# Expert output stores as two halves, and a bias table of 16 shifted copies loaded by GpSimd, in a one-core decoder-trunk kernel

### Which function is being tuned?

```python
def rel_bucket(dist):                       # 32 buckets of distance
    ...
s_own = einsum(q, k) * scale + bias_a[rel_bucket(dist_own)]        # attention scores, 16 heads in all

def block_ffn(args):                        # one expert: x is its tokens, D = 1024, hidden = 512
    hdn = jax.nn.silu(xb @ w_gate[e]) * (xb @ w_up[e])
    return hdn @ w_down[e]
...
return jnp.zeros_like(x2).at[tok_rows].add(yr * g_rows[:, None])   # each token adds its two experts
```

### What was edited?

Each expert's output is stored by two DMAs, one for each half of the partitions, each a plain 64 rows x 512 columns; every count of `st_y` and of the overflow path's `st` doubles. The DRAM table holds 16 shifted copies in place of 128. `BM` is loaded in eight DMAs of 16 partitions, each from a column offset smaller by 16. All bias loads leave ACT's program and go to POOL's, after its router loads, behind waits for the second block of attention input weights and for the table's stores. `SMASK` repeats the same four shifts for its eight sequences where it took them from different copies. The number of loads counted on `ld_bias` is now 17 in place of 10.

```diff
-    table_d = nc.dram_tensor("bias_table", [128, 17, TABLE_W], F32).ap()
+    SHIFTS = 16
+    N_BIAS = 128 // SHIFTS + 9
+    table_d = nc.dram_tensor("bias_table", [SHIFTS, 17, TABLE_W], F32).ap()
...
     def store_count(layer, e):
-        return 16 * (layer * (NE // NYO) + e // NYO + 1)
+        return 32 * (layer * (NE // NYO) + e // NYO + 1)
...
+        pitch = 17 * TABLE_W
+        pool.wait_ge(ld_win[1], 16)
+        pool.wait_ge(st_tab, 32)
+        for a in range(128 // SHIFTS):
+            rows = slice(SHIFTS * a, SHIFTS * (a + 1))
+            pool.dma_start(BM[rows], skew(DIST0 - 128 - SHIFTS * a, [[pitch - 1, SHIFTS], [TABLE_W, 17], [1, 256]])).then_inc(ld_bias, 16)
+        for q in range(4):
+            for g in range(2):
+                pool.dma_start(SBIAS[32 * q:32 * q + 32, g, :],
+                               skew(DIST0 - PAST + 8 * g * TABLE_W, [[TABLE_W, 8], [pitch - 1, 4], [1, NK_S]])).then_inc(ld_bias, 16)
+        pool.dma_start(SMASK[0:NS, :], skew(DIST0 - PAST + 16 * TABLE_W, [[0, 8], [pitch - 1, 4], [1, NK_S]])).then_inc(ld_bias, 16)
         pool.wait_ge(proj_evac, len(PROJ))
...
-                pool.wait_ge(ld_bias, 16 * 10)
+                pool.wait_ge(ld_bias, 16 * N_BIAS)
...
-        def load_biases():
-            act.wait_ge(st_tab, 32)
...
-            act.dma_start(BM, skew(DIST0 - 128, [[pitch - 1, 128], [TABLE_W, 17], [1, 256]])).then_inc(ld_bias, 16)
...
-                          TAB[lo:lo + n, :].unsqueeze(1).to_broadcast([n, 128, TABLE_W])).then_inc(st_tab, 16)
+                          TAB[lo:lo + n, :].unsqueeze(1).to_broadcast([n, SHIFTS, TABLE_W])).then_inc(st_tab, 16)
...
-                return act.dma_start(table[bass.ds(row0, CAP)].rearrange("j (h n) -> h j n", h=2),
-                                     y).then_inc(done, 16)
+                for h in range(2):
+                    act.dma_start(table[bass.ds(row0, CAP), 512 * h:512 * h + 512], y[CAP * h:CAP * h + CAP]).then_inc(done, 16)
...
-                wait(act, st_y[b], store_count(layer, e) - 16)
+                wait(act, st_y[b], store_count(layer, e) - 32)
```

More of the change, by code:

```diff
@@ L401, in experts @@
                 sp.wait_ge(s["dn"], n_more)
-                sp.wait_ge(s["st"], 16 * n_more)
+                sp.wait_ge(s["st"], 32 * n_more)
             with sp.Else():
@@ L465, in _, with skew @@
             pool.dma_start(RBI[:, i, NG:NG + NE], t["b_router_expert"][i].partition_broadcast(128)).then_inc(ld_small, 16)
+        def skew(offset, dims):
+            return bass.AP(tensor=table_d.tensor, offset=offset, ap=dims)
+        pitch = 17 * TABLE_W
[9 more added lines that the diff above has]
+        pool.dma_start(SMASK[0:NS, :], skew(DIST0 - PAST + 16 * TABLE_W, [[0, 8], [pitch - 1, 4], [1, NK_S]])).then_inc(ld_bias, 16)
         pool.wait_ge(proj_evac, len(PROJ))
@@ L534, in experts @@
                             bounds_check=NTOK - 1, oob_is_err=False).then_inc(s["gath"], 16)
-                pool.wait_ge(s["st"], 16 * n_more)
+                pool.wait_ge(s["st"], 32 * n_more)
             with pool.Else():
@@ L539, in experts @@
             for k in range(NYO):
-                pool.wait_ge(st_y[k], 16 * (NE // NYO) * (layer + 1))
+                pool.wait_ge(st_y[k], 32 * (NE // NYO) * (layer + 1))
             for j in range(6):
@@ L580, in _ @@
         act.dma_start(PGT[0:1, :].bitcast(I32), t["page_table"].rearrange("(o b) n -> o (b n)", o=1)).then_inc(ld_pt, 16)
-        def load_biases():
-            act.wait_ge(st_tab, 32)
-            def skew(offset, dims):
-                return bass.AP(tensor=table_d.tensor, offset=offset, ap=dims)
-            pitch = 17 * TABLE_W
-            act.dma_start(BM, skew(DIST0 - 128, [[pitch - 1, 128], [TABLE_W, 17], [1, 256]])).then_inc(ld_bias, 16)
[L589 to L593, removed]
         def evac_xT(k, steps=range(3)):
@@ L624, in _ @@
             act.dma_start(table_d[:, lo:lo + n, :].rearrange("p h n -> h p n"),
-                          TAB[lo:lo + n, :].unsqueeze(1).to_broadcast([n, 128, TABLE_W])).then_inc(st_tab, 16)
+                          TAB[lo:lo + n, :].unsqueeze(1).to_broadcast([n, SHIFTS, TABLE_W])).then_inc(st_tab, 16)
         evac_xT(0)
         for g, (_, _, n, chunk, tile, col) in enumerate(PROJ):
-            if g == 12:
-                load_biases()
             act.wait_ge(proj_psum, g + 1)
@@ L748, in experts @@
             for k in range(NYO):
-                act.wait_ge(st_y[k], 16 * (NE // NYO) * (layer + 1))
+                act.wait_ge(st_y[k], 32 * (NE // NYO) * (layer + 1))
             with act.If(full > 0):
@@ L758, in experts @@
                         act.wait_ge(s["dn"], n + 1)
-                        act.wait_ge(s["st"], 16 * n)
+                        act.wait_ge(s["st"], 32 * n)
                         copy(YO[0:2 * CAP, 0, :], bank[6][0:2 * CAP, :]).then_inc(s["y"], 1)
@@ L762, in experts @@
                         store(n * CAP, ymore_d[layer], YO[0:2 * CAP, 0, :], s["st"])
-                act.wait_ge(s["st"], 16 * n_more)
+                act.wait_ge(s["st"], 32 * n_more)
             with act.Else():
@@ L817, in _ @@
             dve.wait_ge(idx_acc, i + 1)
-        dve.wait_ge(ld_bias, 16 * 10)
+        dve.wait_ge(ld_bias, 16 * N_BIAS)
         def select_top(scores, rounds, rows):
@@ L1097, in experts @@
                         V_.tensor_copy(HT[:, 0, :, :], bank[4][:, 0:FC * CAP].rearrange("p (f n) -> p f n", f=FC)).then_inc(s["hTe"], 1)
-                dve.wait_ge(s["st"], 16 * n_more)
+                dve.wait_ge(s["st"], 32 * n_more)
             with dve.Else():
@@ L1507, in experts @@
                         down(HT[:, 0, :, :], WD[0], bank[6]).then_inc(s["dn"], 1)
-                pe.wait_ge(s["st"], 16 * n_more)
+                pe.wait_ge(s["st"], 32 * n_more)
             with pe.Else():
```

### What does the profiler show before the change?

One profiled execution on the slowest core, in us unless ns is written; L12 is line 12 of the kernel. 1 busy time (PEld: TensorE's weight loads), 2 busy tenths in 40 slices (PEclk: granted clock), 3 DMA queues, 4 the chain that ended last, 5 costly groups with the idle time before them and its releaser, 6 DMA issues.

```text
span 1829.3 us, 14683 instructions
## 1 busy us (share of the span) xinstructions
PE 1320.9 (72%) x5744; PEld 609.6 (33%) x5744; DVE 333.2 (18%) x1056; ACT 201.1 (11%) x457; POOL 94.5 (5%) x132
## 2 busy tenths in 40 slices
PE   5998998797666677667662998697746776677580
PEld 3674544332222222222221774332312222222230
DVE  0017435310000110010004224411001001110004
ACT  1113321010000100000011001011000000000010
POOL 1000211000000000000002000100000000000002
PEclk9985599698878888788885998698877888888885
DMA  9542238699867887788746333499985877887742
GB/s 224 200 163 61 67 116 329 248 401 421 332 270 297 351 349 303 298 351 330 309 189 209 152 138 154 183 380 421 383 327 226 341 323 301 356 349 299 314 190 90
DMA packets 101882, 491.27 MB, mean 269 GB/s; under 512 B 12623, under 2 KB 21999, under 8 KB 85428
## 3 DMA queue, kind: packets, MB, share of 16 engines
q1 hardware_dynamic: 80772, 452.70, 61.9%
q10 hardware_dynamic: 13840, 25.12, 4.5%
q0 software_dynamic: 7200, 12.49, 2.2%
HBM read 476.93 MB, written 25.40 MB: 275 GB/s over the span
## 4 chain that ended last, share of the span: by engine, by line
ACTq 49%; PE 31%; DMA 6%; DVE 4%; ACT 4%; issue 4%; POOL 1%; POOLq 0%; SPq 0%; DVEq 0%
ACTq L708 48%; PE bank L1532 5%; PE bank L1416 5%; PE bank L1189 4%; ACT mem L572 3%; DMA mem<-w_exp_up 3%; PE bank L1267 3%; PE bank L1431 3%; PE bank L1151 3%; DMA slot_out<-mem 1%; PE bank L1187 1%; PE bank L1242 1%; PE bank L1224 1%; PE bank L1419 1%; ACTq L624 1%
## 5 line engine op out<-in xcount | busy, mean ns | idle before, releaser
L1419 PE MATMUL bank<-mem 128*64 128x512 f32 x1024 | 549.7, 699 | 16.8 <-DMA mem<-w_exp_up 16.8
L1416 PE MATMUL bank<-mem 128*64 128x512 f32 x1024 | 550.8, 699 | 5.3 <-ACT mem L572 3.0
L1151 PE MATMUL bank<-mem 128*128 128x128 f32 (+4 forms) x798 | 133.4, 310 | 413.0 <-DVE mem L1075 318.9
L1151 PEld LDWEIGHTS bank<-mem 128*128 128x128 f32 (+4 forms) x798 | 98.4, 182 | 516.4 <-issue 413.9
L1416 PEld LDWEIGHTS bank<-mem 128*64 128x64 f32 x1024 | 157.5, 161 | 318.4 <-issue 307.8
L1431 PE MATMUL bank<-mem 128*64 128x512 f32 x1024 | 236.9, 605 | 2.1 <-DVE mem L1080 2.1
L1075 DVE TENSOR_TENSOR mem<-mem,bank 64x512 f32<-64x512 f32 x64 | 44.2, 691 | 1007.9 <-ACT mem L575 1007.9
L1419 PEld LDWEIGHTS bank<-mem 128*64 128x64 f32 x1024 | 158.0, 161 | 44.0 <-issue 22.7
L572 ACT COPY mem<-bank 128x512 f32<-128x512 f32 (+8 forms) x275 | 124.9, 492 | 426.0 <-PE bank L1151 162.4
L575 ACT ACTIVATE mem<-bank 64x512 f32<-64x512 f32 x64 | 37.6, 588 | 1056.7 <-issue 913.6
L1431 PEld LDWEIGHTS bank<-mem 128*64 128x64 f32 x1024 | 69.1, 138 | 122.1 <-issue 115.7
(11 more groups left out here) (170 smaller groups left out, 609.4 us busy)
## 6 DMA issues: line engine op xcount, KB each, us to landing
mem<-w_exp_gate SPq DMA_DIRECT2D x64, 2048.0 KB, 17.4
mem<-w_exp_up SPq DMA_DIRECT2D x64, 2048.0 KB, 22.5
mem<-w_exp_down SPq DMA_DIRECT2D x64, 2048.0 KB, 13.2
slot_out<-mem ACTq DMA_DIRECT2D x64, 256.0 KB
mem<-w_conv_in SPq DMA_DIRECT2D x6, 2048.0 KB, 15.6
mem<-w_attn_in SPq DMA_DIRECT2D x5, 2048.0 KB, 24.4
mem<-w_attn_out SPq DMA_DIRECT2D x1, 4096.0 KB, 14.2
mem<-cache_k_a SPq DMA_DIRECT2D x16, 256.0 KB, 2.6
```

The source lines that it names most:

```text
L1151: return nc.tensor.transpose(out, in_, ID[0:n, 0:n] if n is not None else ID[CAP:2 * CAP, CAP:2 * CAP])
L1416: mm(out[0:CAP, :], x[:, c, :], wg[:, c, :], start=c == 0, stop=c == DC - 1)
L1419: last = mm(out[CAP:2 * CAP, :], x[:, c, :], wu[:, c, :], start=c == 0, stop=c == DC - 1)
```

### What were the times without the change?

| | kernel before |
|---|---|
| median of three runs | 1829.36 us |
| the profiled execution, its time | 1830.99 us |
| the profiled execution, its span | 1829.3 us |
| PE busy | 1320.9 us (72%) |
| VectorE busy | 333.2 us (18%) |
| ACT busy | 201.1 us (11%) |
| POOL busy | 94.5 us (5%) |
| mean granted TensorE clock | 0.83 |
| DMA over the span | 491.27 MB, mean 269 GB/s |
| SP's queue (q1) | 452.70 MB in 80772 packets, 61.9% of 16 engines |
| ACT's queue (q10) | 25.12 MB in 13840 packets, 4.5% of 16 engines |

### Faster or slower?

Faster: a run takes 14.6% less time than it did.

The changed kernel takes 1560.88 us (median of three runs, 1560.66 to 1568.31), against 1829.36 before: a ratio of 0.8536, 95% interval 0.8489 to 0.8584. The prediction was 1562, between 1533 and 1630.

A forecast was written before the change was run, and what follows sets the result against it. It took ACT's expert-store issue, held by two full DMA engines, to bound the kernel. Gains 119.3 + 116.7 + 20.7 + 10.7 = 267.4 from 1830.99 left 1563.6, less 1.6 gave 1562 us; range 1533 to 1630.

The forecast's parts named there:

- Two engines, and ACT held by their queues: Expert stores before the change: two DMA engines carry them, and ACT waits for room in their queues, median 19.6 us.
- The share of 0.79: Mean DMA busy share while ACT is held, 1320 to 1700 us; two full engines would give 0.78.
- The 21.1 us: Spacing of ACT's held store issues in the old kernel, taken as the length of an expert step.
- one queue's hold leaves the other's issues alone: Expert stages: the hold belongs to ACT's own queue; SP issued a weight load in 0.51 us during a held ACT issue.
- 0.5 us per store, hidden: Expert steps: each new store takes ACT 0.5 us to issue, 1 us per expert, at no price because ACT idles there.
- The step of 16.0 us: Expert stages after the change: weight loads bound each expert at 16.0 us, between 15.7 and 16.9, against PE's 14.4.
- 2.7 + 464 - 5.3 = 461.4: Layer 0 experts: 2.7 us extra for the first load, 29 experts of 16.0 us, last up load 5.3 us earlier.
- 13.4 us from the last load to the last store: End of each expert stage: last store starts 13.4 us after the last load, through PE's step, `down` and ACT's copy.
- PE at the low clock, the first rival: Expert steps: PE at a low clock becomes the bound, 17.5 us per step, 87 us more, 1649 us; chance 0.08.
- The last stores' landing: End of each layer: last stores land in 2.5 us instead of 16.84 and 8.93; gains 20.7 us with 6.4 at the end.
- The start: Program start: smaller table lets PE's projections begin at about 17.8 us instead of 28.50, gain 10.7, between 4 and 13.
- The bias loads: Moved from ACT to POOL: 17 issues of up to 2 us, out by about 60 us, covered by slack; no gain.

The follow-up runs named there:

- the column halves: The changed kernel with each output stored as two DMAs that split the columns, not the partitions, outer DRAM dimension still 2: 1866.92 us, ratio 1.0185.

### Why was the prediction right, point by point?

The landmarks of the changed kernel: SP's loads of the gate weights of expert 3 in both layers,

```profile
345.50 0.33 SPq L379 DMA_DIRECT2D mem<-w_exp_gate  x1
...
1042.58 0.33 SPq L379 DMA_DIRECT2D mem<-w_exp_gate  x1
```

the landing of the last up load of layer 0, and those of each layer's last store,

```profile
774.61 31.24 DMA mem<-w_exp_up
...
822.12 2.38 DMA slot_out<-mem
...
1519.38 3.58 DMA slot_out<-mem
```

and the start (instructions in order of time, all engines), with the first block of weights and the bias table's eight loads by GpSimd:

```profile
6.81 0.99 ACTq L628 DMA_DIRECT2D bias_table<-mem  x2
...
10.76 5.17 PE L1153 MATMUL bank<-mem 128*128 128x128 f32 x24 [4.49 <-DMA mem<-x_sample]
...
18.77 15.59 PE L1191 MATMUL bank<-mem 128*128 128x288 f32 x54 [2.83 <-DMA mem<-w_attn_in]
...
24.34 4.63 POOL L477 DMA_DIRECT2D mem<-bias_table  x8 [15.55 <-DMA mem<-w_attn_in]
```

```profile
L339 SPq DMA_DIRECT2D mem<-w_attn_in x1: 426/426/426, 2.8 to 2.8; - x1
...
DMA to landing us min/median/max: 15.9/15.9/15.9
...
L477 POOL DMA_DIRECT2D mem<-bias_table x8: 577/578/628, 24.3 to 28.4; - x8
...
DMA to landing us min/median/max: 9.5/15.7/20.4
```

| stretch | before | after | gain | predicted |
|---|---|---|---|---|
| to the start of the expert stage, layer 0 | 352.6 | 345.5 | 7.1 | 10.7 |
| its length, to where the chain's landing of the last store begins | 599.4 | 476.6 | 122.8 | 119.3 |
| from there to the expert stage of layer 1 | 236.9 | 220.5 | 16.4 | 14.3 |
| its length | 596.8 | 476.8 | 120.0 | 116.7 |
| from there to the end | 43.6 | 39.8 | 3.8 | 6.4 |
| span | 1829.3 | 1559.2 | 270.1 | 267.4 |

**Two engines, and ACT held by their queues.** The first half is right. The share of 0.79 was the number that gave it away, and the kernels with an outer dimension of 2, 4, 8 and 16 bear it out. The second half is a reading of the chain and not the cause of the length: "a step of the experts lasts as long as a held store plus about 1.5 us" describes the chain, but the steps follow the bytes of the fullest engine with the hold or without it. The 21.1 us are the mean of 20 spacings of ACT's issues between 1275.8 and 1697.9; the weights land every 19.9 to 20.0 us. The sum did not suffer by this, since it starts from the measured stages (599.4 and 596.8). No run removed the hold and left the two engines as they were; the nearest, the column halves, has a hold shorter by 3.5 to 4.4 us per expert and steps longer by 0.6 to 0.8. That one queue's hold leaves the other's issues alone was right in both directions: after the change ACT's stores cost 0.5 us, while SP's issues of gate weights between 440 and 800 take 1.9 us at the median and up to 4.8. That they wait for room is inferred.

**0.5 us per store, hidden.** Right, 0.49. Even four per expert are hidden.

**The step of 16.0 us.** Right as a mean: the up load of expert 31 lands at 774.6 + 31.2 = 805.9, 460.4 us after 345.5, and the prediction has 2.7 + 464 - 5.3 = 461.4. By bytes the steady step is 15.7, the lower bound; by landings it is 15.9. The first steps are slower (the rate is 410 GB/s from 360 to 430).

**13.4 us from the last load to the last store.** Too long by 1 to 2.4: from the last up load's landing to the last store it took 16.3 us in layer 0 (822.1 less 805.9), where I had 18.7, and 17.8 in layer 1 (1519.4 less 1501.6). In layer 0 PE was at its full clock (1.00) from 800 to 822. That is most of the 3.5 us by which layer 0 gained more than predicted; in layer 1, of 3.3 us, 2.4 came from the loads (459.0 us to the last up load's landing, forecast 461.4).

**PE at the low clock, the first rival.** It stays a small matter. The chain of waits at 616 to 630:

```profile
584.08 31.90 DMA mem<-w_exp_up
...
617.10 0.56 PE bank L1421
...
617.68 0.84 PE bank L1421
...
620.95 0.42 PE bank L1421
...
625.90 3.61 PE bank L1433 x16
...
630.49 32.75 DMA mem<-w_exp_up
```

A landing ends a pause of 2.2 us on average and at most 4.1 (20 pauses from 440 to 800); here three pairs run at the low level (0.84 us, granted 0.50, 1.2 GHz) and two partly, the rest at 0.42 (granted 1.00, 2.4 GHz), and the step still ends before the next landing, at 631.6. The mean is 0.93 where it was 0.82.

**The last stores' landing.** 2.4 and 3.6 us against the 2.5 taken. The end of the program gained 2.6 us less than forecast for that reason and because the work behind it took 1.5 us longer. Between the layers 1.9 us more were gained than the landing explains (16.4, of which 14.5 by the landing); I take them for scatter.

**The start.** PE's projections begin at 18.77, not 17.8: not ACT but the first weight block sets it, which lands at 2.8 + 15.9 = 18.7, where I had put 16. That is 9.7 us gained there. Of these, 2.6 are lost on the way to the experts: 8 matmuls of the output projection take 5.1 us in place of 3.5, as PE's clock is low in them (granted 0.69 from 266 to 271, 1.00 before), and the gather before the first expert lands after 4.9 us in place of 3.4. I take both for scatter: the second profile of the same kernel starts its expert stage at 341.6, a gain of 11.0 in place of 7.1.

**The bias loads.** They cost POOL 9.6 us for 17 issues, under a third of what I allowed, and nothing waits for them. But they are slow to land, 9.5 to 20 us for the table's, and the fourth weight block beside them takes 19.7 us in place of 12.2. The slack covers both, as predicted.

The 1.1 us between forecast and median is luck: errors of 3 us in each stretch cancel, and two measurements of the changed kernel have medians of 1560.9 and 1561.1 with executions up to 7 us higher.

### What carries over to other kernels?

A mean DMA share like 0.8 while queues hold their issuers is a sign that some engines are full and others not: look for stretches at a small share, work out the bytes per engine for the shape of each store, and compare the fullest engine's with the step. The chain of waits names who was held, and that need not be what sets the pace. In this kernel an outermost dimension of 2, 4 or 8 on the DRAM side of the store cost more than storing by two or four DMAs whose outermost dimension is a multiple of 16. Where a long issue can't be avoided, what stands behind it in its engine's program decides its price.

### What did the runs show of the hardware that I had not expected?

The same bytes as two DMAs of 1 KB pieces, in place of one of 2 KB pieces, made the kernel 1.9% slower than before (1866.9 us) and let the holds bunch: up to 37 us in one step, 1 us in another. Number of DMAs and size of pieces changed together there, so which of them did it stays open. An issue of 16 heads x 128 copies lasts 17.0 us at the start of the program and 17.1 behind the first evacuation, and one of 16 x 16 copies 0.6 us. GpSimd's loads of 16 partitions in pieces of 1 KB took 9.5 to 20.4 us to land for 278 KB each.
